# Attention scores from high and low parts: three rounded products for one full-precision product

## The chip, the cores and the metric

The kernel runs on one core of a Trainium2 chip. The metric is the device time of one execution in microseconds (us), taken as the median of several runs. The engines named below are TensorE (PE in the profile; PEld is its weight load), VectorE (DVE), ScalarE (ACT), GpSimd (POOL) and SyncE (SP, which here only issues DMAs). Each engine works through its own instruction list in order, and the lists meet at semaphores.

## The reference

Two transformer blocks are computed one after the other on 256 tokens of width 1024, all in float32. The first one has, besides a gated linear attention branch and an MLP, a grouped-query attention: 8 query heads, 2 key/value heads of width 128, queries from the 256 tokens, keys and values from the same 256 tokens and 256 context tokens.

```python
qx = apply_rope(rms_norm(split_heads(aq, N_Q_HEADS, HEAD_DIM), q_norm), cos, sin)
kx = apply_rope(rms_norm(split_heads(ak, N_KV_HEADS, HEAD_DIM), k_norm), cos, sin)
kc = rms_norm(split_heads(ak_c, N_KV_HEADS, HEAD_DIM), k_norm)
attn_x = gqa_attention(qx, jnp.concatenate([kx, kc], axis=1), jnp.concatenate([vx, vc], axis=1))

def one_block(q_blk):
    s = jnp.einsum('bqhgd,bkhd->bhgqk', q_blk, k, preferred_element_type=jnp.float32) * (HEAD_DIM ** -0.5)
    p = jax.nn.softmax(s, axis=-1).astype(v.dtype)
    return jnp.einsum('bhgqk,bkhd->bqhgd', p, v)
```

The scores are thus 16 blocks (8 heads by 2 tiles of 128 queries), each 128 queries by 512 keys.

## The kernel before, in words

Most matrix products are made from two parts of each operand. ACT rounds an operand to a shorter float (type fp32r in the trace), the high part; DVE subtracts it from the operand and rounds the rest, the low part. PE then adds three products: low by high, high by high, high by low (`product`, L673 to L682; the matmul itself is L680). `hi_part` (L1229) is the ACT step and `lo_part` (L1662) the DVE step, so in the profile L1230 and L1663 are all splits of the program, of weights (`w_hi`, `w_lo` from `raw`) and of activations (`act_hi`, `act_lo`). A few products, the attention scores among them, are made from float32 operands by one matmul, which the profile shows as two records.

The order of work is written out by hand. `mixer1_plan` (L226) makes one list of steps, and every engine walks the same list and does its share of each step. A weight tile such as `go0` is multiplied in 8 pieces (`("mm", name, group, piece)`, 6 matmuls of L680 each in this stage). `woven` (L131) puts between the pieces the rounding (`round`, ACT) and the cutting (`cut`, DVE) of the next tile's four weight units, and the steps of a list `side`, spread evenly by their number: after piece i of 8 all side steps up to (i + 1) * len(side) // 8 have been issued. With `ada=n` four steps of a running sum of modulation weights (DVE, L1689 and L1693, two instructions of 128x512 each) stand behind pieces 4 to 7. The tiles of this stage run in the order aq1, ga0, go0, go1, ga1, wba0.

The side steps that matter here are these.

- `("rope", "q", 3)` (DVE, L1905 to L1918): rotates the second half of the queries, then makes the query scales that the score maxima are multiplied with.
- `("qkturn", 0)` and `("qkturn", 1)`: PE turns queries and keys (transposes, L826) into PSUM banks, the first step key blocks 0 and 1 and query blocks 2 and 3, the second query blocks 4 and 5. ACT copies them out to `k_t` and `q_t` (L1610), the last one DVE (L2286). A query block holds two heads.
- `("att", i)`, i from 0 to 18. On PE (L829 to L859): the score of block i (L841), the product of the probabilities of block i - 3 with the values (L851), the transposes of the probabilities of block i - 2 (L858). On ACT (L1363): the exponential of block i (L1369), the rounding of the head's output for odd i - 3 (L1230), the copy of the turned probabilities of block i - 2 (L1380). On DVE (L1920): the maximum of block i (L1924), its scaled negative (L1925), the reciprocal and scaling of block i - 1 (L1930, L1931), the low part of the head's output for odd i - 3 (L1663). The score of block i waits for the exponential of block i - 2, since it writes the same bank.

Around the change the list reads: in `ga0` the step `("qkturn", 0)` and then `("rope", "q", 3)`; in `go0` the steps att 0, att 1, `("qkturn", 1)`, att 2, att 3, and att 4 and att 5 together behind the last piece; in `go1` att 6 to att 13, one behind each piece; in `ga1` the rest.

## Time and profile before

| | before |
|---|---|
| median of 3 runs | 928.27 us (928.24 to 928.74) |
| the profiled execution | 928.34 us |
| its span, first to last instruction | 926.5 us |
| PE busy | 898.4 us, 97% of the span |
| DVE busy | 621.6 us, 67% |
| ACT busy | 482.6 us, 52% |
| attention, first score to last score | 215.95 to 271.90 us |

The span is what the hardware profiler saw between the first and the last instruction; 1.8 us of the execution lie outside it. Busy shares are means over stages that differ: in the attention stage DVE has far more to do than its 67% says. A row of the timeline shows start, duration, engine, line, operation, output and inputs, and the number of instructions merged into it; the bracket at its end is the idle time of the engine just before, and what ended it.

### The profile page before, as it was taken

The page shows a single profiled execution, that of the slowest core. Times are in us where ns is not written, and L with a number is a line of the kernel's source. Part 1 is how long each engine was busy: PE and PEld are TensorE (multiplying, and loading weights), DVE is VectorE, ACT ScalarE, POOL GpSimd, SP SyncE. Part 2 cuts the span into 40 slices and gives each one's busy share as a digit, 9 for nine tenths or more (in the row PEclk, how much of TensorE's full clock was granted, in tenths as well). Part 3 has the DMA queues.
Part 4 walks back from the last instruction along what each step waited for, and adds up shares of the span by engine and source line. Part 5 has one row for each costly group of instructions (what it writes and reads, how often), then busy time and mean ns, then how long its engine had stood idle before and what let it go on. Part 6 is the DMA issues. An engine that isn't in the chain of part 4 may idle for free.

```text
span 926.5 us, 14178 instructions
## 1 busy us (share of the span) xinstructions
PE 898.4 (97%) x5158; PEld 767.9 (83%) x5158; DVE 621.6 (67%) x979; ACT 482.6 (52%) x763; POOL 9.7 (1%) x21
## 2 busy tenths in 40 slices
PE   6999999999999999999999999999999999999994
PEld 2788888887788887889999998897888999999983
DVE  1748779879687978775555557766777855555575
ACT  4645545565656575464444444443645644444554
POOL 0200000000000000000000000000000000000000
PEclk9999999999999999999999999999999999999997
DMA  9945212325346877646555557254334765555521
GB/s 361 329 150 193 80 55 92 109 96 187 116 146 218 265 244 246 206 140 221 183 182 181 181 185 268 98 184 147 121 113 158 235 230 202 194 184 181 181 92 45
DMA packets 45375, 162.10 MB, mean 175 GB/s; under 512 B 5615, under 2 KB 5759, under 8 KB 45328
## 3 DMA queue, kind: packets, MB, share of 16 engines
q1 hardware_dynamic: 42896, 155.73, 49.6%
q0 software_dynamic: 1296, 4.02, 1.4%
q10 hardware_dynamic: 1136, 1.70, 0.5%
q8 instruction: 32, 0.52, 0.2%
q14 instruction: 15, 0.12, 0.0%
HBM read 160.39 MB, written 1.05 MB: 174 GB/s over the span
## 4 chain that ended last, share of the span: by engine, by line
PE 79%; DVE 10%; DMA 5%; ACT 4%; issue 2%; SPq 1%; ACTq 0%; DVEq 0%
PE bank L680 65%; DVE w_lo L1663 3%; DMA raw<-in_stream 2%; DMA raw<-in_early 2%; PE bank L851 2%; PE bank L934 1%; DMA arena<-in_early 1%; PE bank L1131 1%; ACT w_hi L1230 1%; PE bank L841 1%; PE bank L954 1%; PE bank L949 1%; PE bank L858 1%; PE bank L799 1%; DVE small L1693 1%
## 5 line engine op out<-in xcount | busy, mean ns | idle before, releaser
L1663 DVE TENSOR_TENSOR w_lo<-raw,w_hi 128x1024 fp32r<-128x1024 f32 x244 | 287.8, 1220 | 165.7 <-ACT w_hi L1230 165.3
L1230 ACT ACTIVATE w_hi<-raw 128x1024 fp32r<-128x1024 f32 x244 | 244.5, 1051 | 194.0 <-PE bank L680 165.8
L680 PE MATMUL bank<-w_hi,act_lo 128*128 128x512 f32 x720 | 292.8, 407 | 0.1
L680 PE MATMUL bank<-w_lo,act_hi 128*128 128x512 f32 x720 | 281.3, 391 | 0.0
L680 PE MATMUL bank<-w_hi,act_hi 128*128 128x512 f32 x720 | 280.8, 390 | 0.0
L680 PE MATMUL bank<-act_lo,w_hi 128*128 128x256 f32 x640 | 182.4, 285 | 1.9 <-DVE act_lo L1663 1.2
L680 PE MATMUL bank<-act_hi,w_hi 128*128 128x256 f32 x640 | 181.1, 283 | 0.0
L680 PE MATMUL bank<-act_hi,w_lo 128*128 128x256 f32 x640 | 181.0, 283 | 0.0
L680 PEld LDWEIGHTS bank<-w_lo,act_hi 128*128 128x128 f32 x720 | 135.1, 188 | 29.4
L680 PEld LDWEIGHTS bank<-w_hi,act_lo 128*128 128x128 f32 x720 | 135.5, 188 | 26.8 <-issue 1.7
L680 PEld LDWEIGHTS bank<-w_hi,act_hi 128*128 128x128 f32 x720 | 135.6, 188 | 26.0 <-issue 1.2
L680 PEld LDWEIGHTS bank<-act_lo,w_hi 128*128 128x128 f32 x640 | 122.6, 192 | 4.2 <-DVE act_lo L1663 2.0
L680 PEld LDWEIGHTS bank<-act_hi,w_hi 128*128 128x128 f32 x640 | 122.7, 192 | 0.5
L680 PEld LDWEIGHTS bank<-act_hi,w_lo 128*128 128x128 f32 x640 | 122.7, 192 | 0.0
L1663 DVE TENSOR_TENSOR act_lo<-arena,act_hi 128x512 fp32r<-128x512 f32 (+1 forms) x65 | 42.2, 687 | 6.4 <-ACT act_hi L1230 5.6
L1693 DVE SCALAR_TENSOR_TENSOR small<-raw,silu_c,small 128x512 f32<-128x512 f32 x56 | 42.0, 751 | 6.1 <-DMA raw<-in_stream 4.3
L1293 ACT ACTIVATE arena<-bank 128x512 f32<-128x512 f32 x42 | 24.6, 597 | 27.7 <-PE bank L680 27.6
L1230 ACT ACTIVATE act_hi<-arena 128x512 fp32r<-128x512 f32 (+1 forms) x33 | 19.9, 633 | 31.1 <-DVE arena L1774 26.4
L1426 ACT ACTIVATE arena<-arena 128x256 f32<-128x256 f32 x64 | 24.1, 426 | 22.5 <-DVE arena L2004 20.0
L2011 DVE TENSOR_TENSOR arena<-arena 128x512 f32<-128x512 f32 x32 | 22.0, 687 | 9.3 <-ACT arena L1426 9.1
L1369 ACT ACTIVATE arena<-bank,stat,mg 128x512 f32<-128x512 f32 x16 | 12.5, 779 | 25.9 <-DVE stat L1925 25.9
L851 PEld LDWEIGHTS bank<-arena 128*128 128x128 f32 x128 | 16.5, 191 | 8.6 <-issue 4.3
(253 smaller groups left out, 789.3 us busy)
## 6 DMA issues: line engine op xcount, KB each, us to landing
raw<-in_stream SPq DMA_DIRECT2D x278, 512.0 KB, 4.4
arena<-in_early SPq DMA_DIRECT2D x12, 512.0 KB, 10.1
raw<-in_early SPq DMA_DIRECT2D x4, 512.0 KB, 15.4
res<-in_x ACTq DMA_DIRECT2D x1, 1024.0 KB, 8.9
arena<-in_ctx SPq DMA_DIRECT2D x1, 1024.0 KB, 14.5
res<-in_x POOLq DMA_DIRECT2D x1, 1024.0 KB, 7.5
arena<-in_norm_final POOLq DMA_DIRECT2D x1, 512.0 KB, 4.3
arena<-in_ple_b POOLq DMA_DIRECT2D x1, 512.0 KB, 5.3
```

Of the source, the lines that this page charges most:

```text
L680: last = pe.matmul(o, left, right, start=start and m == 0, stop=stop and m == 2, skip_group_check=shared)
L799: last = pe.transpose(psum[4 + b][:, k * P:(k + 1) * P], source[:, t, c:c + P], ident)
L841: pe.matmul(psum[4 + i % 2][:, :], q_t[:, h, t * P:(t + 1) * P], k_t[:, h // (QH // KVH), :], start=True, stop=True).then_inc(score_done, 1)
L851: last = pe.matmul(psum[7][:, t * P:(t + 1) * P], kv[:, c, c0:c0 + HD], prob_t[:, c, :], start=(c == 0), stop=(c == 3))
L858: last = pe.transpose(psum[6][:, c * P:(c + 1) * P], prob[:, j % 3, c * P:(c + 1) * P], ident)
L1230: return act.activation(o, i, ACT.Copy)
L1293: act.activation(o, i, ACT.Copy, scale=scale).then_inc(evac_act, 1)
L1369: act.activation(prob[:, i % 3, :], psum[4 + i % 2][:, :], ACT.Exp, bias=stat[:, 0, i:i + 1], scale=q_scale[:, 0, at:at + 1], accum_out=st ...
L1426: ins = act.activation(gx_z[k % 3][:, m].rearrange("p (n h t) -> p n h t", h=2, t=LEVELS[k % N_LVL]), crossed(gx_d[k % 2], m, LEVELS[k % N ...
L1663: return dve.tensor_tensor(o, x, hi.bitcast(F32), ALU.subtract)
L1693: ins = dve.scalar_tensor_tensor(out=ada_sum, in0=w, scalar=c, in1=ada_sum, op0=ALU.mult, op1=ALU.add)
L2011: dve.tensor_tensor(gx_z[k % 3], gx_z[k % 3], keys_queries(h), ALU.mult).then_inc(lv_z, 1)
```

## The change: what it does

Every score is now made by `product` from high and low parts, three rounded matmuls for one float32 matmul. For this the turned queries are no longer copied to `q_t`: ACT rounds them from PSUM straight into the second half of `act_hi`, two heads a block (`act_hi[:, h, T:2 * T]`; the half of the activation tiles that held the context tokens and is free by now), and DVE writes the rest to `act_lo`. Key block 0 goes to `small_hi`/`small_lo`. Key block 1 is still copied to `k_t`, and once the eight scores of key head 0 are done it is split from there into the same tiles, by a new side step `("keys", 1)` in `go1` between att 7 and att 8.

```diff
-    p.woven("go1", att[6:14], ada=8)
+    p.woven("go1", att[6:8] + [("keys", 1)] + att[8:14], ada=8)
...
-        def qk_target(n):
-
-            return k_t[:, n, :] if n < 2 else q_t[:, 2 * n - 4:2 * n - 2, :].rearrange("p h t -> p (h t)")
+        def qk_parts(n, bank):
+
+            if n == 0:
+                return key_hi, key_lo, bank[:, :]
+            h = slice(2 * n - 4, 2 * n - 2)
+            return act_hi[:, h, T:2 * T], act_lo[:, h, T:2 * T], bank[:, :].rearrange("p (h t) -> p h t", h=2)
...
-                    if n >= 4:
-                        pe.wait_ge(qkt_act, n - 3)
+                    if n == 4:
+                        pe.wait_ge(qkt_dve, 1)
+                    if n == 5:
+                        pe.wait_ge(qkt_act, 2)
...
                     if i == 0:
-                        pe.wait_ge(qkt_act, 4)
+                        pe.wait_ge(qkt_dve, 3)
                     if i == 2:
-                        pe.wait_ge(qkt_act, 5)
-                        pe.wait_ge(qkt_dve, 1)
+                        pe.wait_ge(qkt_dve, 5)
+                    if i == N_ATT // KVH:
+                        pe.wait_ge(keys_lo, 1)
                     if i >= 2:
                         pe.wait_ge(exp_done, i - 1)
-                    pe.matmul(psum[4 + i % 2][:, :], q_t[:, h, t * P:(t + 1) * P], k_t[:, h // (QH // KVH), :],
-                              start=True, stop=True).then_inc(score_done, 1)
+                    product(psum[4 + i % 2][:, :], (key_hi, key_lo), (act_hi[:, h], act_lo[:, h]),
+                            slice(T + t * P, T + (t + 1) * P), slice(0, 2 * T), True, True).then_inc(score_done, 1)
...
-                        if n < 5:
-                            act.wait_ge(qkt_done, n + 1)
-                            act.activation(qk_target(n), psum[bank][:, :], ACT.Copy).then_inc(qkt_act, 1)
+                        act.wait_ge(qkt_done, n + 1)
+                        if n == 1:
+                            act.activation(k_t[:, 1, :], psum[bank][:, :], ACT.Copy).then_inc(qkt_act, 1)
+                        else:
+                            hi, _, turned_block = qk_parts(n, psum[bank])
+                            hi_part(hi, turned_block).then_inc(qkt_act, 1)
+                elif kind == "keys":
+                    act.wait_ge(qkt_act, 2)
+                    act.wait_ge(score_done, N_ATT // KVH)
+                    hi_part(key_hi, k_t[:, 1, :]).then_inc(keys_hi, 1)
...
-                        if n == 5:
-                            dve.wait_ge(qkt_done, n + 1)
-                            dve.tensor_copy(qk_target(n), psum[bank][:, :]).then_inc(qkt_dve, 1)
+                        if n != 1:
+                            dve.wait_ge(qkt_act, n + 1)
+                            hi, lo, turned_block = qk_parts(n, psum[bank])
+                            lo_part(lo, turned_block, hi).then_inc(qkt_dve, 1)
+                elif kind == "keys":
+                    dve.wait_ge(keys_hi, 1)
+                    lo_part(key_lo, k_t[:, 1, :], key_hi).then_inc(keys_lo, 1)
```

The new step makes the side list of `go1` nine long, so the spreading shifts: att 8 stands behind piece 3 instead of piece 2, att 9 to att 12 one piece later each, and att 12 and att 13 stand together behind the last piece.

The first place is DVE at the first turning, in `ga0`, before:

```order
L1711 TENSOR_SCALAR stat<-stat 128x16 [waits dve_chain]
L1663 TENSOR_TENSOR w_lo<-raw,w_hi 128x1024 [waits hi_done]
L1905 TENSOR_TENSOR arena<-arena,rope 128x512 [waits evac_act]
L1908 TENSOR_TENSOR arena<-arena,rope 128x8x32 x2
L1910 TENSOR_TENSOR arena<-arena 128x512 [waits dve_chain]
```

and now, where L1677 is `lo_part` and L1919 to L1924 are the rotation (line numbers of the changed kernel):

```order
L1725 TENSOR_SCALAR stat<-stat 128x16 [waits dve_chain]
L1677 TENSOR_TENSOR small_lo<-bank,small_hi 128x512 [waits qkt_act]
L1677 TENSOR_TENSOR act_lo<-bank,act_hi 128x2x256 [waits qkt_act] x2
L1677 TENSOR_TENSOR w_lo<-raw,w_hi 128x1024 [waits hi_done]
L1919 TENSOR_TENSOR arena<-arena,rope 128x512 [waits evac_act]
L1922 TENSOR_TENSOR arena<-arena,rope 128x8x32 x2
L1924 TENSOR_TENSOR arena<-arena 128x512 [waits dve_chain]
```

Three low parts, each behind a wait for ACT, now stand ahead of the weight cut and of the rotation of the queries.

The second place is PE in `go1` between att 7 and att 8. Before, one piece (6 matmuls) stands between the transposes of att 7 and the score of att 8:

```order
L858 MATMUL bank<-consts,arena 128x128 x3
L680 MATMUL bank<-w_hi,act_lo 128x512 [waits unit_cut]
L680 MATMUL bank<-w_hi,act_hi 128x512
L680 MATMUL bank<-w_lo,act_hi 128x512
L680 MATMUL bank<-w_hi,act_lo 128x512
L680 MATMUL bank<-w_hi,act_hi 128x512
L680 MATMUL bank<-w_lo,act_hi 128x512
L841 MATMUL bank<-arena 128x512 [waits exp_done]
```

and now the second of two pieces, and the score of att 8 as three matmuls (L684 is the matmul of `product`):

```order
L684 MATMUL bank<-w_hi,act_lo 128x512 [waits unit_cut]
L684 MATMUL bank<-w_hi,act_hi 128x512
L684 MATMUL bank<-w_lo,act_hi 128x512
L684 MATMUL bank<-w_hi,act_lo 128x512
L684 MATMUL bank<-w_hi,act_hi 128x512
L684 MATMUL bank<-w_lo,act_hi 128x512
L684 MATMUL bank<-small_hi,act_lo 128x512 [waits exp_done,keys_lo]
L684 MATMUL bank<-small_hi,act_hi 128x512
L684 MATMUL bank<-small_lo,act_hi 128x512
L858 MATMUL bank<-arena 128x128 [waits pt_evac]
```

The score of att 8 waits for the second key block's low part, with one more piece ahead of it.

## Rows read from the trace of the kernel before

**Rows 1.** Part 1 of the page: busy time, share, instructions.

```profile
PE 898.4 (97%) x5158; PEld 767.9 (83%) x5158; DVE 621.6 (67%) x979; ACT 482.6 (52%) x763; POOL 9.7 (1%) x21
```

**Rows 2.** Busy time by stretch: PE, PEld, DVE, ACT, POOL, then clock, DMA share, GB/s.

```profile
213.00:222.00 9.00, 9.00 (x38) 6.74 (x37) 8.66 (x20) 6.49 (x10) 0.00 (x0) 1.00 0.33 113
222.00:230.00 8.00, 6.74 (x34) 4.54 (x33) 7.79 (x16) 3.30 (x8) 0.00 (x0) 1.00 0.83 272
```

**Rows 3.** The chain of waits, one attention step: start, duration, what.

```profile
242.33 0.86 PE bank L841 x2
243.19 0.89 PE bank L851 x8
244.08 0.44 PE bank L858 x4
244.51 1.39 PE bank L680 x6
```

**Rows 4.** Low and high parts from PSUM: duration min/median/max in ns, forms.

```profile
L1663 DVE TENSOR_TENSOR act_lo<-bank,act_hi x12: 424/425/693, 235.2 to 377.5; 128x256 fp32r<-128x256 f32 x8, 128x512 fp32r<-128x512 f32 x4
L1230 ACT ACTIVATE act_hi<-bank x12: 371/380/599, 234.8 to 376.9; 128x256 fp32r<-128x256 f32 x8, 128x512 fp32r<-128x512 f32 x4
```

**Rows 5.** Timeline at the first turning, DVE and ACT.

```profile
211.83 0.17 DVE L1711 TENSOR_SCALAR stat<-stat 128x16 f32<-128x16 f32 x1
211.91 1.22 DVE L1663 TENSOR_TENSOR w_lo<-raw,w_hi 128x1024 fp32r<-128x1024 f32 x1
212.40 2.04 ACT L1610 ACTIVATE arena<-bank 128x512 f32<-128x512 f32 x4
213.05 0.68 DVE L1905 TENSOR_TENSOR arena<-arena,rope 128x512 f32<-128x512 f32 x1
```

**Rows 6.** Timeline from score 1's maximum to score 2, all engines.

```profile
222.21 0.16 DVE L1925 TENSOR_TENSOR stat<-stat,mg 128x1 f32<-128x1 f32 x1
...
222.88 1.22 DVE L1663 TENSOR_TENSOR w_lo<-raw,w_hi 128x1024 fp32r<-128x1024 f32 x1
...
223.65 0.60 ACT L1610 ACTIVATE arena<-bank 128x512 f32<-128x512 f32 x1
223.82 0.40 PE L680 MATMUL bank<-w_lo,act_hi 128*128 128x512 f32 x1
224.01 0.69 DVE L2286 COPY arena<-bank 128x512 f32<-128x512 f32 x1
...
224.80 1.10 PE L841 MATMUL bank<-arena 128*128 128x512 f32 x2 [0.59 <-ACT arena L1610]
```

**Rows 7.** Timeline at scores 4 and 5, which stand together.

```profile
232.07 1.02 PE L841 MATMUL bank<-arena 128*128 128x512 f32 x2
...
235.80 1.13 PE L851 MATMUL bank<-arena 128*128 128x128 f32 x8 [0.52 <-ACT arena L1380]
```

**Rows 8.** Timeline at scores 6, 7, 11 and the rest.

```profile
238.59 1.02 PE L841 MATMUL bank<-arena 128*128 128x512 f32 x2
...
242.16 1.02 PE L841 MATMUL bank<-arena 128*128 128x512 f32 x2
...
245.40 1.05 ACT L1230 ACTIVATE w_hi<-raw 128x1024 fp32r<-128x1024 f32 x1
...
257.35 1.02 PE L841 MATMUL bank<-arena 128*128 128x512 f32 x2
...
259.59 0.68 DVE L1924 TENSOR_REDUCE stat<-bank 128x1 f32<-128x512 f32 x1
```

**Rows 9.** PE at the program's start and end.

```profile
5.30 3.33 PE L1160 MATMUL bank<-arena,small 128*32 128x512 f32 x8 [5.30 <-DVE small L2237]
...
17.31 1.05 PE L1160 MATMUL bank<-raw,small 128*32 128x512 f32 x4
...
913.11 0.39 PE L680 MATMUL bank<-w_lo,act_hi 128*128 128x512 f32 x1
```

**Rows 10.** Busy time by stretch behind the last matmul, columns as in rows 2.

```profile
917.00:918.00 1.00, 0.00 (x0) 0.00 (x0) 0.15 (x1) 0.86 (x1) 0.00 (x0) 0.63 0.64 240
```

More of the change, by code:

```diff
@@ L418, in build @@
         q_in = tiles2(10)
-        q_t = slots(12, 2).rearrange("p (h t) -> p h t", h=QH)
+        key_hi, key_lo = (s[:, 0:2 * T] for s in (small_hi, small_lo))
         prob = slots(14, 2)[:, 0:3 * NC].rearrange("p (b k) -> p b k", b=3)
@@ L545, in build @@
         q_sq = sem("q_sq")
+        keys_hi, keys_lo = sem("keys_hi"), sem("keys_lo")
         score_done, nmax_ready, exp_done, prob_ready = (
```

## The prediction

> **What bounds the kernel now.** I read the page's totals first. PE is busy 97% of the span [rows 1], so time taken from PE counts where nothing else ends the waits, and an edit that makes PE wait costs in full. Next the chain of waits through the attention: an attention step is a score of 0.86 us, four products with the values 0.89, four transposes 0.44 and six weight matmuls 1.39, together 3.58 us, all PE [rows 3]. Then the table by stretch, since the totals hide a stage: from 213 to 222 us DVE is busy 8.66 of 9 us, from 222 to 230 it is busy 7.79 of 8 us, and there PE is busy only 6.74 of 8 [rows 2]. So for this stretch, around both turnings and the first scores, DVE sets the pace. Last the timeline there, to see who releases score 2: PE ends its piece near 224.05 (the last matmul starts 223.82, and starts in a run are 0.23 apart) and starts score 2 at 224.80, 0.10 after DVE's copy of the last query block ended (224.01 + 0.69) [rows 6].
>
> **What a score costs.** It goes from one float32 matmul, 0.86 us, to three of the form of L680, of which six take 1.39, so 0.695 for three [rows 3]. That is 0.165 less, 2.6 us over 16 scores if PE were the bound at all of them. It is the form of the weight products around the scores, so I take their price and no bounds beyond 0.01.
>
> **The first turning.** DVE gets three low parts. One of 128x512 from PSUM takes 0.69 us (the maximum in its row) [rows 4], and DVE starts an instruction 0.08 before its predecessor's end (211.91 + 1.22 = 213.13, next start 213.05) [rows 5]. Each waits for ACT. ACT's four copies take 2.04; with the same 0.60 for a rounding of that shape as for a copy [rows 4, 6] they end at 213.00, 213.48, 213.96 and 214.44, and the second is key block 1, still a copy. DVE is ready at 211.92, where its weight cut started; now it stands idle until 213.02, subtracts key block 0 until 213.71, query block 2 from 213.98 to 214.67, block 3 from 214.59 to 215.28. The weight cut then runs 215.20 to 216.42 and the rotation of the queries starts at 216.34 instead of 213.05: **3.29 us late**. The cut belongs to `go0`'s last weight unit, which PE reads only in the piece behind score 1, and score 1 cannot start before 215.95 + 0.86 + 2 x 1.39 = 219.6: nothing. Score 0 starts at 215.95 in the table and now waits for the third low part, 215.28: nothing either. But behind the rotation on DVE stand the query scales, the maxima of scores 0 and 1 and two more cuts, with no gap in which to catch up [rows 2].
>
> **The second turning.** Score 1's scaled maximum moves from 222.21 to 225.50. ACT's exponential waits for it, and behind that exponential ACT has the group's evacuation and the block that was copied at 223.65; so the rounding of block 4 runs 226.94 to 227.54, of block 5 (pitch 0.48, as above) 227.42 to 228.02. DVE's cut moves from 222.88 to 226.17, ends at 227.39, and then the two low parts run 227.56 to 228.25 and 228.17 to 228.86. Score 2 waits for both: it starts 0.10 later, at **228.96 instead of 224.80, 4.16 us later**. PE, ready at 223.72 (two scores shorter), stands idle for 5.24 us, where it stood 0.75. What follows is in the same order at the same distances on DVE (its next cut is late by the same 4.16), and up to score 4 PE waits on DVE and ACT, so the two scores in between give nothing back.
>
> **From score 4 on.** The product behind score 5 waits 0.52 us for ACT's copy, whose chain begins at score 4 [rows 7]: one score shorter, -0.17. Scores 6 and 7: PE is the bound, -0.33; score 7 starts at 242.16 + 3.99 - 0.17 = 245.98.
>
> **The new step for key block 1.** On ACT it stands behind a weight rounding which started 3.24 us after score 7 (245.40 against 242.16) and takes 1.05 [rows 8]. With the shorter score: 249.05 to 250.10, the rounding of the key block until 250.6, DVE's low part 250.65 to 251.34, score 8 at 251.44. PE gets there, with the extra piece, at 245.98 + 0.695 + 0.89 + 0.44 + 2.78 = 250.79. So it waits **0.65 us**. Without the extra piece it would have been 2.0.
>
> **Scores 8 to 13.** Six shorter scores, -0.99. Against that, 12 and 13 now stand together, as 4 and 5 do. There PE idles 0.52; with two shorter scores between the chain's ends and one in the chain 0.69. But here DVE also carries the running sums and is already late: score 11 starts at 257.35 and is done 0.86 later, its maximum starts at 259.59, 1.4 us behind that [rows 8]. Bounds for the idle time are 0.5 (the pair of before) and 2.1 (0.69 with all of that lateness). I take **1.1 us**, nearer to the pair: PE's own chain still absorbs most of that lateness before, yet five scores' worth of DVE work now stands where four stood. Scores 14 and 15: -0.33.
>
> **The sum.** 4.16 - 0.17 - 0.33 + 0.65 - 0.99 + 1.1 - 0.33 = +4.1 us. The other new ACT and DVE work lies beside PE. Nor can PE give much back later: of its 926.5 - 898.4 = 28.1 idle us [rows 1] 5.3 lie ahead of its first matmul and 13.0 behind its last [rows 9], 1.3 in the stretch treated here [rows 2], which leaves 8.5 in all the rest of the program. Against its own time, 928.34, this gives **932.4 us**; the median of the runs shown, 928.27, is the same within 0.1. For the first terms the bounds are: the low part 0.42 to 0.69 each (the shorter is for half the elements) [rows 4], which at the lower end takes 5 x 0.27 = 1.3 us off; a rounding slower than the copy by at most 0.05 at three links of the chain, 0.2 up.
>
> **Rivals.**
>
> *The clock falls in the hole.* The program's last matmul starts at 913.11 and takes 0.39, and between 917 and 918 us the granted clock is 0.63 on average, on its way from the level of 2.4 to that of 1.2 GHz [rows 9, 10]: it fell some 4 us after PE's last work. The new hole is 5.2 us long, and behind the first matmul no wait of before is near that length. At the program's start, after 5.3 us without work, eight records of a matmul took 3.33 us, where four took 1.05 later [rows 9]: a slow stretch of some 3.3 us. PE has 0.695 + 0.44 + 1.39 + 0.695 = 3.2 us of work between score 2 and its next wait, which is 1.26 - 0.59 = 0.67 long before [rows 2, 6] and 1.0 with two shorter scores. At half speed for 3.3 us PE is put off by 1.65, so 0.65 beyond the wait; at half speed for all of that work, by 2.2. So +0.65 to +2.2: 933.0 to 934.6. The Trainium skill, "TensorE: Matmul & The Clock Gate", Part 1, says that the slow level is the default and that activity is what releases it, so that a pause can cost a second ramp. The trace agrees where it can, at the program's two ends.
>
> *The first turning's low parts fit in.* If the rotation is not delayed (ACT ready sooner than the copies say, or DVE regaining its lead by the second turning), only the second turning is late: block 4 rounded by 224.25, its low part 224.27 to 224.96, block 5's 224.88 to 225.57, against the copy's end at 224.70: +0.87. Then 0.87 - 0.17 - 0.33 + 0.65 - 0.99 + 1.1 - 0.33 = +0.8, 929.1 us. For it speaks only that DVE's lateness is no PE wait at first; against it DVE's 16.45 busy of 17 us [rows 2].
>
> *PE stays the bound, and the change gains.* If all low parts lie in shadow, the time falls by the whole 16 x 0.165: 925.7 us. This is decided at score 2: its last low part would have to end by 223.7, and even the old copy, which had no low parts ahead of it, ended at 224.70 [rows 6]. Mixed cases (score 2 late by 1 to 2 us, and no wait at the keys or the pair) give 926.7 to 927.7.
>
> *DVE falls behind for good.* With a step of 3.41 instead of 3.58 us and the sums still on DVE, the maxima of scores 9 to 13 set PE's pace: 5 x 0.165 = 0.8 lost again, and the pair at its upper bound, +1.0: 934.2.
>
> **Chances.** Forecast 932.4 (931.4 to 932.9) 0.40; clock 0.27; DVE behind 0.12; fit-in 0.10; gain or mixed 0.08; the rest, 0.03, above 935. What a measurement of this kernel can tell from no change is about 0.2%, that is 926.4 to 930.1 us. The fit-in and the mixed cases fall in it, the late ones lie beyond. Faster 0.04, same 0.14, slower 0.82. The range for 8 in 10 runs from 929.6, which is low parts at the shorter bound and the pair at its lower (930.5) and half of the way on to the fit-in case, to 934.8, just past the slow clock and the slow DVE.
>
> **What would show it.** In the changed profile: three products where a score was, 0.69 to 0.70 us; DVE's rotation of the second query half starting about 3.3 us later; PE idle some 5 us ahead of score 2, ended by a low part on DVE; a wait of about 0.65 ahead of score 8 and of about 1 behind score 13; the last score 4.1 us later than 271.90, and the distance from there to the end as before. A granted clock below 1 after the hole shows the first rival. If the rotation starts less than 2 us late, or PE's hole is below 3 us, the forecast is wrong at its first step.

## The result, and the profile after

| | before | changed |
|---|---|---|
| median of 5 runs each | 928.70 us (928.24 to 929.28) | 932.85 us (931.73 to 933.47) |
| ratio, 95% interval | | 1.0046 (1.0033 to 1.0058) |
| the profiled execution | 928.34 us | 932.85 us |
| its span | 926.5 us | 931.0 us |

The change makes the kernel slower by 4.2 us, 0.46%; 932.4 was forecast. Timed once more later (`e8_again` below) it had a ratio of 1.0041 (1.0027 to 1.0055).

The totals of the page, which answer to [rows 1], show nothing of it:

```profile
PE 898.5 (97%) x5174; PEld 771.9 (83%) x5174; DVE 625.0 (67%) x984; ACT 483.9 (52%) x765; POOL 9.7 (1%) x21
```

PE is busy as long as before (what its shorter scores save is used up in part by a stretch at a slow clock, shown below) and the span is 4.5 us longer: it is waits. The summary of PE's waits from 210 to 280 us names them (total, times, longest, in us):

```profile
PE bank L684 <- DVE act_lo L1677: 5.1, 1, 5.1
PE bank L858 <- ACT arena L1387: 1.6, 2, 0.9
PE bank L684 <- DVE small_lo L1677: 0.5, 1, 0.5
```

The first turning's first transpose, before and after:

```profile
210.09 1.91 PE L826 MATMUL bank<-consts,arena 128*128 128x128 f32 x16
211.23 1.91 PE L832 MATMUL bank<-consts,arena 128*128 128x128 f32 x16
```

So 1.14 us of the 4.5 lie ahead of everything that was changed. Most of it is one wait of PE near 82 us, 1.32 us long at L941, against 0.36 before (there the line is L934) and 0.38 in the second profile of the same changed kernel. From here on positions are compared counted from that transpose. The timeline at the first turning, DVE and ACT, answers to [rows 5]:

```profile
213.54 0.58 ACT L1237 ACTIVATE small_hi<-bank 128x512 fp32r<-128x512 f32 x1
214.02 0.59 ACT L1617 ACTIVATE arena<-bank 128x512 f32<-128x512 f32 x1
214.15 0.69 DVE L1677 TENSOR_TENSOR small_lo<-bank,small_hi 128x512 fp32r<-128x512 f32 x1 [1.02 <-ACT small_hi L1237]
214.49 1.09 ACT L1237 ACTIVATE act_hi<-bank 128x512 fp32r<-128x512 f32 x2
215.13 1.29 DVE L1677 TENSOR_TENSOR act_lo<-bank,act_hi 128x512 fp32r<-128x512 f32 x2 [0.28 <-ACT act_hi L1237]
...
216.33 1.22 DVE L1677 TENSOR_TENSOR w_lo<-raw,w_hi 128x1024 fp32r<-128x1024 f32 x1
217.47 0.68 DVE L1919 TENSOR_TENSOR arena<-arena,rope 128x512 f32<-128x512 f32 x1
```

DVE stands idle 1.02 us, does the three low parts and gets to the cut and the rotation. The rotation starts 217.47 - 211.23 = 6.24 us behind the first transpose, where it was 213.05 - 210.09 = 2.96. And from the second turning on, all engines, answering to [rows 6]:

```profile
224.56 0.40 PE L684 MATMUL bank<-w_lo,act_hi 128*128 128x512 f32 x1
...
228.07 1.08 ACT L1237 ACTIVATE act_hi<-bank 128x512 fp32r<-128x512 f32 x2
228.70 1.29 DVE L1677 TENSOR_TENSOR act_lo<-bank,act_hi 128x512 fp32r<-128x512 f32 x2 [0.18 <-ACT act_hi L1237]
230.04 0.80 PE L684 MATMUL bank<-small_hi,act_lo 128*128 128x512 f32 x1 [5.08 <-DVE act_lo L1677]
230.64 0.63 PE L684 MATMUL bank<-small_hi,act_hi 128*128 128x512 f32 x1
231.06 0.63 PE L684 MATMUL bank<-small_lo,act_hi 128*128 128x512 f32 x1
...
234.68 1.05 PE L858 MATMUL bank<-arena 128*128 128x128 f32 x8
...
252.57 0.50 PE L684 MATMUL bank<-small_hi,act_lo 128*128 128x512 f32 x1 [0.49 <-DVE small_lo L1677]
...
270.95 1.13 PE L858 MATMUL bank<-arena 128*128 128x128 f32 x8 [0.88 <-ACT arena L1387]
...
277.14 0.39 PE L684 MATMUL bank<-small_hi,act_lo 128*128 128x512 f32 x1
```

PE's hole ahead of score 2 is 5.08 us long. The three matmuls there last 0.80, 0.63, 0.63 instead of 0.50, 0.39, 0.39: the clock had fallen. The table by stretch has it (the third figure from the end is the granted clock):

```profile
228.00:229.00 1.00, 0.00 (x0) 0.00 (x0) 0.82 (x2) 1.00 (x3) 0.00 (x0) 1.00 0.91 299
229.00:230.00 1.00, 0.00 (x0) 0.00 (x0) 1.00 (x3) 0.16 (x1) 0.00 (x0) 0.73 0.79 197
...
232.00:233.00 1.00, 1.00 (x5) 0.90 (x4) 0.96 (x3) 0.00 (x0) 0.00 (x0) 0.56 0.59 119
233.00:234.00 1.00, 1.00 (x6) 0.78 (x6) 0.96 (x4) 0.86 (x3) 0.00 (x0) 1.00 1.04 332
```

The clock fell from the full level (2.4 GHz) to half of it (1.2 GHz) near 229.5 and was back near 232.9. The product with the values at 234.68 starts without a wait, where PE would have waited some 1.0 us at the full clock (1.01 in `e2_awake` below): the slow stretch used that wait up and cost next to nothing beyond it. The last score starts at 277.14 - 211.23 = 65.91, before, by the row below, at 271.90 - 210.09 = 61.81: 4.10 us later.

```profile
271.90 1.02 PE L841 MATMUL bank<-arena 128*128 128x512 f32 x2
```

### The profile page after: what moved, and what is told of

Same layout as the page of the kernel before. It is cut to its first block, busy times and chain, and to the rows that moved or that the text cites. A ratio compares the mean times of both kernels' runs of the same rounds, so it can differ in the third digit from the quotient of the medians.

```text
span 931.0 us, 14219 instructions
## 1 busy us (share of the span) xinstructions
PE 898.5 (97%) x5174; PEld 771.9 (83%) x5174; DVE 625.0 (67%) x984; ACT 483.9 (52%) x765; POOL 9.7 (1%) x21
## 3 DMA queue, kind: packets, MB, share of 16 engines
HBM read 160.39 MB, written 1.05 MB: 173 GB/s over the span
## 4 chain that ended last, share of the span: by engine, by line
PE 82%; DVE 9%; ACT 4%; DMA 3%; issue 2%; SPq 1%; ACTq 0%; DVEq 0%
PE bank L684 69%; DVE w_lo L1677 2%; DMA raw<-in_early 2%; PE bank L858 1%; PE bank L941 1%; DMA arena<-in_early 1%; PE bank L1138 1%; ACT w_hi L1237 1%; PE bank L865 1%; PE bank L961 1%; PE bank L956 1%; PE bank L803 1%; DMA raw<-in_stream 1%; PE bank L879 1%; DVE act_lo L1677 1%
## 5 line engine op out<-in xcount | busy, mean ns | idle before, releaser
L1677 DVE TENSOR_TENSOR w_lo<-raw,w_hi 128x1024 fp32r<-128x1024 f32 x244 | 288.0, 1220 | 166.0 <-ACT w_hi L1237 165.5
L684 PE MATMUL bank<-w_hi,act_lo 128*128 128x512 f32 x720 | 292.3, 406 | 0.1
L684 PE MATMUL bank<-w_lo,act_hi 128*128 128x512 f32 x720 | 281.2, 391 | 0.0
L684 PE MATMUL bank<-w_hi,act_hi 128*128 128x512 f32 x720 | 280.9, 390 | 0.0
L684 PE MATMUL bank<-act_lo,w_hi 128*128 128x256 f32 x640 | 182.3, 285 | 1.9 <-DVE act_lo L1677 1.2
L684 PE MATMUL bank<-act_hi,w_hi 128*128 128x256 f32 x640 | 181.1, 283 | 0.0
L684 PE MATMUL bank<-act_hi,w_lo 128*128 128x256 f32 x640 | 181.1, 283 | 0.0
L684 PEld LDWEIGHTS bank<-w_lo,act_hi 128*128 128x128 f32 x720 | 135.2, 188 | 29.3
L684 PEld LDWEIGHTS bank<-w_hi,act_lo 128*128 128x128 f32 x720 | 135.7, 188 | 26.3 <-issue 1.4
L684 PEld LDWEIGHTS bank<-w_hi,act_hi 128*128 128x128 f32 x720 | 135.7, 189 | 25.9 <-issue 1.0
L684 PEld LDWEIGHTS bank<-act_lo,w_hi 128*128 128x128 f32 x640 | 122.6, 192 | 4.2 <-DVE act_lo L1677 2.0
L684 PEld LDWEIGHTS bank<-act_hi,w_hi 128*128 128x128 f32 x640 | 122.7, 192 | 0.5
L684 PEld LDWEIGHTS bank<-act_hi,w_lo 128*128 128x128 f32 x640 | 122.7, 192 | 0.0
L1677 DVE TENSOR_TENSOR act_lo<-arena,act_hi 128x512 fp32r<-128x512 f32 (+1 forms) x65 | 42.2, 686 | 6.4 <-ACT act_hi L1237 5.6
L941 PEld LDWEIGHTS bank<-arena 128*128 128x128 f32 x128 | 18.9, 190 | 5.0 <-DVE arena L2025 1.7
```

The costliest lines, as they stand in the source:

```text
L684: last = pe.matmul(o, left, right, start=start and m == 0, stop=stop and m == 2, skip_group_check=shared)
L941: last = pe.matmul(o[:, t * P:t * P + P], z[:, 0, tile[t]], z[:, 1, queries], start=True, stop=True)
L1677: return dve.tensor_tensor(o, x, hi.bitcast(F32), ALU.subtract)
```

## The experiments

Line numbers are those of each kernel: L684, L694 and L698 are the matmul of `product`, L858, L868 and L872 the product with the values, L704 the end of a running sum. "The maxima" are DVE's maxima of the 16 scores, counted from the first turning's first transpose and compared with before. In the changed kernel they stand +3.3 us (scores 0, 1), +4.16 (2, 3), +4.03 (4, 5), ... and +3.93 for the last.

### The low parts alone, taken away: `e1_no_low`

DVE makes no low part of queries and keys, and PE reads high parts in their place. The scores therefore lack their low terms: this version shows what the time is made of and is no replacement.

```diff
-                            lo_part(lo, turned_block, hi).then_inc(qkt_dve, 1)
...
-                    lo_part(key_lo, k_t[:, 1, :], key_hi).then_inc(keys_lo, 1)
...
-                    product(psum[4 + i % 2][:, :], (key_hi, key_lo), (act_hi[:, h], act_lo[:, h]),
+                    product(psum[4 + i % 2][:, :], (key_hi, key_hi), (act_hi[:, h], act_hi[:, h]),
```

> The changed kernel without DVE's low parts of queries and keys: PE's three score matmuls read the high parts in place of the low ones (so the scores lack their low terms). Theory (DVE's added work ahead of score 2 is the cost): score 2 waits only for ACT's rounding of block 5, as late as the old copy, so its lateness of 4.1 us goes; what is left is the gain of shorter scores less the pair of scores 12 and 13: about -1.1 us against the kernel before, 927.3 to 928.0. Rival (PE's side costs: three matmuls and their waits, or the shifted weave): it stays at 931 or above.

Measured 926.14 us (8 runs), ratio 0.9974 (0.9964 to 0.9984): faster than before. PE's first score of the second turning, without DVE's low parts:

```profile
227.49 0.96 PE L684 MATMUL bank<-small_hi,act_hi 128*128 128x512 f32 x3 [0.96 <-ACT act_hi L1237]
```

The rotation is back where it was (0.0), the hole is 0.96 us, and the last maximum is 1.60 us ahead of before. The direction is as expected, the gain 1 to 2 us larger. Part of that is DVE's copy of the last block, which is gone too (the maxima of scores 2 and 3 are 0.6 early). The profiled execution took 928.76, the longest of the eight: in it PE waited 1.25 us near 82 us, as in the first profile of the changed kernel, and the clock was at half from 84.7 to 88.1 (0.50 between 85 and 86 us). So the shorter scores are worth what they promise once DVE does nothing for them; the six low parts (five at the turnings, one of key block 1) and what they push cost 6.5 us (932.66, the median of 10 runs of the changed kernel, less 926.14).

### The same, added to the kernel before: `e3_lows_added`

DVE makes the three subtractions of the first turning, whose results nobody reads, and PE waits for them before it uses the banks again and before score 0.

```diff
+                        if n in (0, 2, 3):
+                            dve.wait_ge(qkt_act, n + 1)
...
+                            dve.tensor_tensor(lo, src, copy, ALU.subtract).then_inc(qkt_dve, 1)
```

> The kernel before with one thing added: at the first turning DVE subtracts each of the three copies from its bank, three instructions of the shape and with the waits of the low parts (their results are not used). Theory: the rotation of the second half of the queries starts 3.3 us late, and score 2 too; with nothing gained on PE the time is 3.0 to 3.4 us above the kernel before, 931.7 to 932.1. Rival (the lateness is absorbed before score 2, or PE gives it back later): within 0.5 us of the kernel before.

933.58 us (6 runs, 932.66 to 937.69), ratio 1.0063 (1.0047 to 1.0079), above the expectation. Up to score 2 it goes as expected: rotation +3.28, maxima of 0, 1 and 2 +3.28. Then +3.73 and +3.93. PE had a hole of 3.87 us, until 228.02, and the clock fell near 229.3, when PE had been at work again for 1.3 us. All 3.4 us at half clock thus lay under work, and the wait behind score 3 that could take some of it is 0.67 us in the kernel before (1.26 less 0.59, [rows 2, 6]), where it is 1.0 in the changed one. It was used up and 0.65 us were left.

```profile
228.02 1.10 PE L843 MATMUL bank<-arena 128*128 128x512 f32 x2 [3.87 <-ACT arena L1612]
```

```profile
226.00:228.00 2.00, 0.00 (x0) 0.01 (x1) 2.00 (x4) 1.47 (x4) 0.00 (x0) 1.00 0.88 281
228.00:230.00 2.00, 1.98 (x8) 1.37 (x9) 1.97 (x3) 0.00 (x0) 0.00 (x0) 0.83 0.75 174
230.00:232.00 2.00, 2.00 (x6) 1.54 (x5) 1.93 (x6) 0.93 (x3) 0.00 (x0) 0.50 0.89 291
```

Three subtractions on DVE, with no other edit than PE's waits for them, make the rotation as late as the whole change did. That settles the first step.

### The clock: `e2_awake`, and the changed kernel again: `e8_again`

`e2_awake` gives PE something to do in the hole: five float32 matmuls of the identity, whose result nobody reads (dummy matmuls).

```diff
                         pe.wait_ge(qkt_dve, 5)
+                        pe.wait_ge(exp_done, 1)
+                        keep_awake(psum[4], 5)
```

> The changed kernel with five float32 matmuls of the identity written into score 2's bank while PE waits for the last query block, so that the hole is about 1 us and the clock stays at its high level. Theory (the clock's fall is hidden behind the wait ahead of the first product with the values): the same time as the changed kernel, within 0.3 us of it. Rival (the slow stretch is part of the loss): 0.7 to 2.2 us faster than the changed kernel, 930.7 to 932.2 where that one is at 932.9. The granted clock has to read 1.00 throughout the stretch for the run to decide.

> The changed kernel once more, unaltered, as the measure for the three others on the same chip and for how far one profiled execution differs from another behind the last score: 932.0 to 933.5 us, last maximum again 3.9 us later than in the kernel before counted from the first turning; the distance from there to the end, 0.55 us shorter than before in the first profile, is expected to be anywhere between -0.8 and +0.2 if that was chance, and again at -0.55 if the change caused it.

`e2_awake` took 932.02 us (5 runs), ratio 1.0038 (1.0025 to 1.0051), clock 1.00 throughout; last maximum +3.89 against +3.93, and ahead of the product with the values behind score 3 a wait of 1.01 us. `e8_again` took 932.47 us (5 runs), and its profile was another one: the last maximum +4.63. The clock, by stretch as for the changed kernel:

```profile
226.00:227.00 1.00, 0.00 (x0) 0.00 (x0) 1.00 (x2) 1.00 (x3) 0.00 (x0) 0.86 0.84 340
227.00:228.00 1.00, 0.00 (x0) 0.00 (x0) 0.82 (x2) 1.00 (x3) 0.00 (x0) 0.50 0.83 193
...
233.00:234.00 1.00, 1.00 (x4) 0.75 (x4) 0.96 (x2) 0.57 (x2) 0.00 (x0) 0.73 0.85 254
```

In the same hole of 5.08 us it fell about 2 us sooner and was at half for 6.8 us instead of 3.4, so that 0.70 us more was left over behind PE's reserve. Against `e2_awake` the same kernel thus pays 0.04 us in one execution and 0.74 in another. The medians (932.66 of 10 runs without the dummy matmuls, 932.02 of 5 with them) differ in the same sense, but the intervals of the ratios overlap; about half a microsecond is likely, not shown.

The distance from the last maximum to the end, 0.55 us shorter than before in the first profile, was 0.12 shorter in this one, and between -0.76 and +0.19 in the profiles of `e1` to `e4`. That is a difference from one execution to another and no effect of the change.

### The pair of steps: `e4_gap`

The kernel before with only the spreading of the changed list, which sets steps 12 and 13 together:

```diff
-    p.woven("go1", att[6:14], ada=8)
+    p.woven("go1", att[6:8] + [None] + att[8:14], ada=8)
```

> The kernel before with an empty ninth entry in go1's side list where the changed kernel has its keys step, so that att 8 to att 12 stand one piece later and att 12 and att 13 together. Theory (the pair costs PE a wait of 0.7 to 1.1 us on ACT's copy): 0.5 to 1.0 us slower than the kernel before, hardly above what can be measured, and a wait of that length ahead of the product behind score 13 in the trace. Rival (the weave is free): no wait there longer than 0.3 us.

928.85 us (11 runs), ratio 1.0003 (0.9993 to 1.0014), not to be told from the kernel before; last maximum +0.49. The wait behind score 13 is there, 0.52 us, less than the 0.7 to 1.1 expected; in the changed kernel it is 0.88, with shorter scores around it.

```profile
265.70 1.13 PE L851 MATMUL bank<-arena 128*128 128x128 f32 x8 [0.52 <-ACT arena L1380]
```

### Can the hole be filled? `e5_late`, `e6_sums`, `e7_both`

`e5_late` puts two weight pieces ahead of score 2; `e6_sums` moves each group of running sums one weight tile later; `e7_both` does both.

```diff
-    p.woven("go0", [None, att[0], None, att[1], ("qkturn", 1)] + att[2:6], ada=7)
-    p.woven("go1", att[6:8] + [("keys", 1)] + att[8:14], ada=8)
+    p.woven("go0", [None, att[0], None, att[1], ("qkturn", 1), None, None, att[2]], ada=7)
+    p.woven("go1", att[3:8] + [("keys", 1)] + att[8:10], ada=8)
```

> The changed kernel with the products of attention step 2 two weight pieces later (two pieces of 1.39 us stand ahead of score 2; the steps behind it move to the next weight groups, the order otherwise as it was). Theory: the hole ahead of score 2 is a wait for DVE and ACT, 5.1 us in the changed kernel; with 2 x 1.39 = 2.8 us of work put into it 2.3 us are left, no work is added, so 2.8 us come back as long as what follows stays in step: 932.85 - 2.8 = about 930.0 us (929.7 to 930.5), the granted clock stays at 1.00 through the hole. Rival, DVE is behind for good (scores after the second turning wait for maxima whatever stands ahead of score 2): the two pieces are only taken from later places, the gain is lost again by the last score, 932.0 us or more.

> The changed kernel with each running-sum group one weight tile later, so that fewer DVE instructions stand between the first turning and score 5. Theory (DVE sets the pace from the first turning to the second): the maximum of score 1 and with it score 2 come 1.1 us sooner, and the products between scores 2 and 5 run without waits for DVE, some 1 us more: 930.3 to 931.3 us. Rival, the sums only press on DVE later on (from 300 us on it then carries them beside the scaled maxima and merges): 932.3 us or more, with score 2 sooner but the last score as late as before.

> Both of the two edits before at once: step 2 two pieces later and the running sums one tile later. If the two gains add up, since the hole of 5.1 us holds both 2.8 and 1.1: 932.85 - 2.8 - 1.1 to 2 = 928.0 to 929.0 us, which would be about the time of the kernel before the change. Rival, they overlap (once the hole is short the sooner maximum gives nothing, because the next wait, for the key block or the pair of steps, is what is late): 929.8 to 930.5 us.

All three are slower than the changed kernel, and my theory was wrong for all three: 934.59 us, ratio 1.0064 (1.0051 to 1.0078); 936.89, 1.0087 (1.0073 to 1.01); 934.69, 1.0067 (1.0053 to 1.0081). The times of the first two lie where their rivals put them, that of the third above both of its values. In `e5_late` the hole did shrink as worked out (2.37 us), and a second one opened 3.5 us later:

```profile
230.31 4.05 DVE L1707 SCALAR_TENSOR_TENSOR small<-raw,silu_c,small 128x512 f32<-128x512 f32 x5
...
234.27 0.68 DVE L1938 TENSOR_REDUCE stat<-bank 128x1 f32<-128x512 f32 x1
...
235.19 0.78 ACT L1376 ACTIVATE arena<-bank,stat,mg 128x512 f32<-128x512 f32 x1 [7.28 <-DVE stat L1939]
...
236.59 2.08 PE L858 MATMUL bank<-arena 128*128 128x128 f32 x8 [4.33 <-ACT arena L1387]
```

With score 2 in a later slot of the list, DVE's running sums, five in a row, stand ahead of its maximum. ACT's exponential of score 2 waits 7.28 us for that maximum, scaled, and ACT's copy of turned probabilities, which PE's product needs, stands behind the exponential in ACT's list. Moving PE's work does not help when DVE's list is what is late. The clock fell in this second hole too and was at half from 234.4 to 241.3 us, although the expectation had it stay up: the eight matmuls at 236.59 took 2.08 us, where 1.05 is usual. So part of the loss is the clock's, and no run separates the two. In `e6_sums` score 2 began 0.4 us sooner and the last maximum was 0.9 us sooner, but the same sums were missing at the other end, at 362 us:

```profile
361.93 1.93 PE L704 MATMUL bank<-small,consts 128*128 128x512 f32 x2 [2.26 <-DVE small L1718]
```

That wait is 2.3 us and brought the slow clock with it (0.63 us a matmul behind it). In `e7_both` the attention's last maximum is 2.3 us sooner than in the changed kernel (+1.66), with no slow clock, and two waits of together 3.7 us at L704 (0.54 and 3.20) take it all back. So the two edits did add up where they were made; what I had left out was the place where the sums are due.

### The order on DVE and ACT: `e13_only_order`

`qkturn` is put in another place on two engines only: on DVE the first turning's low parts behind the weight cut, the second's directly behind the maximum of score 1; on ACT the second turning's roundings ahead of the exponential of score 1.

```diff
+PLAN1_ACT = moved(PLAN1, ("qkturn", 1), ("att", 1), 0)
+PLAN1_DVE = moved(moved(PLAN1, ("qkturn", 1), ("att", 1), 1), ("qkturn", 0), ("rope", "q", 3), 0)
```

> The changed kernel with the order at the two turnings changed on two engines, sums and weave as they are: on DVE the three low parts of the first turning stand behind the weight cut instead of ahead of it (DVE then does not stand idle for 1.1 us while ACT rounds), and the two of the second turning directly behind the maximum of score 1, ahead of two weight cuts; on ACT the two roundings of the second turning stand ahead of the exponential of score 1, so that they no longer wait for DVE. Theory (the hole of 5.1 us is the chain of DVE's low parts, maxima and cuts, with ACT's roundings behind them): -1.1 at the rotation, at least -1.2 for the cut and about -1 for the exponential: the hole shrinks to 1.5 to 2.5 us, the clock does not fall, 929.3 to 930.7 us. Rival, the cuts that are now late are waited for by PE in the next tile, or the maximum of score 3 stands behind them: the waits move behind score 2 and the time is 931.8 us or more.

931.21 us (12 runs), ratio 1.0031 (1.002 to 1.0041): 1.3 to 1.6 us below the changed kernel, a smaller gain than the theory's and a larger one than the rival's. The rotation is +2.15 (1.13 sooner, as expected), the hole 2.54 us, no slow clock. But part of the wait moved, as the rival said:

```profile
226.70 0.50 PE L694 MATMUL bank<-small_hi,act_lo 128*128 128x512 f32 x1 [2.54 <-DVE act_lo L1687]
...
232.33 1.16 PE L868 MATMUL bank<-arena 128*128 128x128 f32 x8 [2.16 <-ACT arena L1397]
```

The last maximum is at +2.53.

### The sums into DVE's gaps: `e9_early`, `e11_order_late`, `e14_gaps`

`e9_early` places the four sum steps of `go0` in `aq0` and `aq1`; `e11_order_late` adds the order above and one weight piece ahead of score 2; `e14_gaps` is that again with the sums moved to places near which the profile shows DVE waiting. The lines below are from the edit of `e14_gaps`.

```diff
+    for at, js in ((("level", 13), (0, 1)), (("rope", "k", 1), (2, 3))):
+        i = p.steps.index(at) + 1
+        p.steps[i:i] = [("ada", 7, j) for j in js]
...
                                       ALU.subtract).then_inc(lv_arg, 1)
+                if s == 13:
+                    ada(7, 0)
+                    ada(7, 1)
```

> The changed kernel with the four running-sum steps of its first attention tile (go0) placed two tiles earlier instead of one later, in aq0 and aq1, where DVE stands idle some 4 us in 15; the rest of the sums stays. Theory (the later group cost what it cost at 360 us, where the sums then were late for PE, and not in the attention): score 2 and all behind it come 1.1 us sooner, as with the later sums, the products between scores 2 and 5 wait less, and nothing is late at 360 us: 930.5 to 931.7 us. Rival, DVE has no real room in aq0 and aq1 (the rotations there are waited for by the turnings): the first turning itself comes later and the time is 932.5 us or more.

> Both edits of the two runs before (sums in aq0 and aq1, order at the turnings) and attention steps 2 and later one weight piece later (1.39 us more ahead of score 2). Theory: together they fill the hole of 5.1 us (1.1 + 1.1 + about 2 + 1.4), what stays are the waits of about 0.5 at the keys and 0.9 at each place where two steps stand together, of which there are now three: 928.0 to 929.3 us, about the time of the kernel before. Rival, the steps that stand closer together at the end give the gain back: 929.8 us or more.

> The kernel of the run before (order at the turnings, attention steps one weight piece later) with the four running-sum steps of go0 moved once more: two of them (2.9 us of DVE work) into the place in gv0 where DVE waited 5.22 us for ACT, inside its level step, and two behind the second rotation step of the keys in aq0, where it waited 3.76 us; the side lists of aq0 and aq1 are as in the changed kernel. Theory (DVE's order, not its total work, is what the change ran into; the sums cost nothing in a gap, and the early waits of 2.4 and 0.7 us with their slow clock go): some 3.5 to 4.5 us less than the run before's 931.5, 927.0 to 928.5 us, not above the kernel before (928.4) and perhaps 0.5 to 1 us below it. Rival, the gaps are only seemingly free, since what ended them waits for weights or slots that the sums now take: 929.5 us or more.

`e9_early`: 937.58 us (6 runs), ratio 1.0085 (1.0064 to 1.0106). Its rival won. The share of idle time over 15 us said nothing of where it lay; the sums came ahead of steps that PE waits for (2.36 and 0.73 us), the first turning began at 216.05 us, and the clock fell twice: near 188.3, 1.3 us after PE was back at work, and once more ahead of score 2 (hole of 3.82 us, at half for 6.8 us). The first of the two:

```profile
184.00:186.00 2.00, 0.58 (x3) 0.15 (x1) 1.96 (x3) 1.62 (x3) 0.00 (x0) 1.00 0.04 6
186.00:188.00 2.00, 1.06 (x5) 0.96 (x6) 1.97 (x5) 0.00 (x0) 0.00 (x0) 1.00 0.79 258
188.00:190.00 2.00, 2.00 (x9) 1.73 (x8) 1.90 (x6) 0.53 (x1) 0.00 (x0) 0.57 0.78 236
```

`e11_order_late`: 931.51 us (12 runs), ratio 1.0028 (1.0016 to 1.004). The hole ahead of score 2 is gone altogether and the last maximum, counted from the first turning, stands 0.64 ahead of before, but the first turning begins at 216.04 us: its profile has the same two waits (0.74 and 2.37 us) and slow clock as that of `e9_early`. `e14_gaps`: **928.50 us** (11 runs), ratio 1.0006 (0.9997 to 1.0015), the same as before within what can be told. From DVE's timeline:

```profile
109.52 0.48 DVE L1717 TENSOR_SCALAR small<-raw,silu_c 128x512 f32<-128x512 f32 x1
110.04 2.40 DVE L1721 SCALAR_TENSOR_TENSOR small<-raw,silu_c,small 128x512 f32<-128x512 f32 x3
112.36 0.69 DVE L2042 TENSOR_TENSOR arena<-arena 128x512 f32<-128x512 f32 x1
...
136.32 0.69 DVE L2042 TENSOR_TENSOR arena<-arena 128x512 f32<-128x512 f32 x1 [5.08 <-ACT arena L1447]
...
173.87 3.18 DVE L1721 SCALAR_TENSOR_TENSOR small<-raw,silu_c,small 128x512 f32<-128x512 f32 x4
177.72 0.69 DVE L1976 SCALAR_TENSOR_TENSOR arena<-bank,arena 128x512 f32<-128x512 f32 x1 [0.48 <-ACT arena L1408]
```

The last two sums went where they were meant to go, into the gap that was 3.76 us long. The first two did not. The gap of 5.22 us for which they were meant still stands empty (5.08 at 136.32). They run near 110 us instead, in a gap that was 1.98 us long in the kernel before, and what follows them on DVE comes 0.8 us later. PE has no wait above 0.45 us from 60 us to the first turning. So the sums cost nothing that can be seen, the first two because nobody waits for those 0.8 us.

What is left of waits for PE in the attention is in its timeline:

```profile
226.89 0.50 PE L698 MATMUL bank<-small_hi,act_lo 128*128 128x512 f32 x1 [0.92 <-DVE act_lo L1691]
231.34 1.16 PE L872 MATMUL bank<-arena 128*128 128x128 f32 x8 [0.98 <-ACT arena L1401]
249.50 0.50 PE L698 MATMUL bank<-small_hi,act_lo 128*128 128x512 f32 x1 [0.19 <-DVE small_lo L1691]
254.34 1.13 PE L872 MATMUL bank<-arena 128*128 128x128 f32 x8 [0.46 <-ACT arena L1401]
261.06 1.13 PE L872 MATMUL bank<-arena 128*128 128x128 f32 x8 [0.88 <-ACT arena L1401]
274.20 1.13 PE L872 MATMUL bank<-arena 128*128 128x128 f32 x8 [0.68 <-ACT arena L1401]
```

Together 4.1 us. The kernel before waits 1.8 us here itself (its 0.59 at score 2 and 1.2 at L851), so that 2.3 of the 16 x 0.165 = 2.6 us that the shorter scores give are lost again; the last maximum stands at +0.22. The first turning begins at 210.88 us, since PE's own work at the end of that running sum (0.9 us, L754) has moved ahead of it with the sums. None of the versions timed beats the kernel before, `e1_no_low` apart, whose scores lack their low terms. Not tried: the sums of `e14_gaps` in the kernel before, without which one can't say how much of `e14_gaps` belongs to the order and how much to the scores.

## Why the prediction was right

The forecast was 932.4 us, measured were 932.85 and 932.47. By its steps:

- **A score** was put at 0.695 us. In steady state scores and the next product start at 243.76 and 244.45: 0.69.
- **First turning**: 3.29 us forecast for the rotation, 6.24 - 2.96 = 3.28 measured; idle 1.02 us (1.1), the three low parts 0.69 each, as in [rows 4]. `e3_lows_added` shows that the low parts alone do it.
- **Second turning**: score 2 was forecast 4.16 late, behind 5.24 us of idle time. It started 230.04 - 211.23 = 18.81 against 224.80 - 210.09 = 14.71 [rows 6], 4.10 late, since it came 0.05 behind the low part's end (228.70 + 1.29) and not 0.10. The bracket's 5.08 us and the forecast's 5.24 are two ways to count: the bracket starts at the last matmul's end, the forecast 0.23 behind its start. Counted in the second way the idle time was 230.04 - 224.79 = 5.25.
- **The key block's step**: 0.65 forecast, 0.49 in the bracket. It is the same difference: the last matmul ahead of score 8 starts at 251.70, and 252.57 - 251.93 = 0.64. The start of score 8 was met as well (251.43 counted as before, 251.44 forecast).
- **The pair**: 1.1 taken between bounds of 0.5 and 2.1; 0.88 measured, 0.52 in `e4_gap`. This term was 0.2 too large. DVE did not fall behind at scores 9 to 13: from a score's start to its maximum it took at most 1.68 us there (score 11), where it was 2.24 before. So the upper bound, and with it the rival of DVE falling behind for good, is out for this order.
- **The sum**: up to score 8 it comes to 4.31 us, and score 8 started 4.30 late (41.34 against 35.65 us behind the first transpose, less 1.39 for the extra piece). The whole sum, 4.1, counts all 16 shorter scores and so belongs behind the last one; there it was 3.93, and the pair is most of the difference. The last score's start, 4.10 late, counts only 15 of them, so that its match with 4.1 to the hundredth is luck. The span grew by 4.5: these 3.93, 1.14 from the stretch ahead of the change, 0.55 less behind the last maximum. The last two are of the size by which executions differ, so the match of the time within 0.45 us is partly luck; the sum up to score 8 is not.
- **Clock rival** (chance 0.27): the mechanism came true, the price did not always. The clock fell in the hole in both profiles. The forecast had it cost 0.65 to 2.2; against `e2_awake` it cost 0.04 and 0.74. The first is below the forecast because 0.6 of the 3.4 us at half clock lay in the hole itself, and most of what the rest cost was taken from a wait that PE would have had anyway (forecast 1.0, in `e2_awake` 1.01). The Trainium skill, "TensorE: Matmul & The Clock Gate", Part 1, which has activity as what releases the clock, agrees with these traces. That in one and the same hole the fall came some 4.5 us after the last matmul's end once and 2.7 us the other time is shown by the traces.
- **Fit-in and gain rivals**: `e1_no_low` shows that they fail at DVE alone: with its low parts gone the gain is there.

## What to carry to other kernels

A product in three rounded matmuls is cheaper on PE than one in float32, but the low part is work for DVE, and its price is read at DVE: how busy it is in that stretch, and what stands behind it in its list. Here 3.45 us more of DVE's work (six subtractions of 0.69 us for one copy) turned a gain of 2.6 us into a loss of 4. Before work is moved to another stretch, look for a single gap as long as the work and for who waits behind it, not for a share of idle time: the same four sums cost nothing that could be seen in gaps of 2.0 and 3.8 us behind which PE was not waiting, and some 5 us in places ahead of steps that PE waits for. And look in the new trace whether they went where they were meant to go.

## What the runs showed of the hardware

- The granted clock fell to half within holes of PE of 5.08 us (the changed kernel, twice), 4.67 (`e6_sums`), 4.33 (`e5_late`) and 3.82 (`e9_early`, ahead of score 2). It also fell when PE was at work again: within 1.4 us behind holes of 3.87 (`e3_lows_added`), 2.36 (`e9_early`), 2.37 (`e11_order_late`) and 2.26 us (`e6_sums`, at 362 us), and 2.3 us behind one of 1.25 (`e1_no_low`, near 85 us). It did not fall at holes of 3.20 (`e7_both`) and 2.54 (`e13_only_order`), nor where five dummy matmuls stood in the hole. So the length of the hole alone does not decide it. The moment differs between executions of one kernel by some 2 us, and with it the cost.
- What a slow clock costs depends on what PE has in hand behind the hole: 0.04 us in the changed kernel (3.4 us at half clock, 2.8 of them under work, 1.0 us in hand) and 0.65 us in `e3_lows_added` (3.4 us, all under work, 0.67 in hand).
